# Turning the attention weights by DMA transposes instead of TensorE in a fused decoder layer

## The diff under test

- A row of P is turned by one DMA with transpose, issued by SyncE, straight from P into PT, in all four tiles. TensorE's transposes (T) and the copies out of PSUM (TD on VectorE, TA on ScalarE) are no longer in the plan. The next user of a buffer P (the exponentials two rows later) and the product wait for the transfer's semaphore; the transfer waits for the exponentials (tile 3) or the row scaling (tiles 0 to 2), and for the product that last read its part of PT.
- Bank 4, which held the turned chunks, joins the banks of the fill units.
- SyncE now walks PLAN: its spills, spill loads, stores and loads of x are issued where the plan has the unit that they follow, among the transposes; load_x follows the second transpose after the last store of a tile.
- The pieces of the norms go to the end of their row instead of being cut among its three parts; a Tanh of one element (PT) is added after norm statistics; gate scores (GS) come after the second Q projection instead of after V; and the last rows of tile 3 are ordered differently.

```diff
@@ -210,6 +210,11 @@
     return 0, w, 128 * (s % together(t))
 
 
+def by_dma(t):
+
+    return t in (0, 1, 2, 3)
+
+
 def turns_of(t, s):
     n = row_chunks(t, s)
     return [range(c, min(c + 8, n)) for c in range(0, n, 8)]
@@ -223,7 +228,7 @@
 def with_norm(units, t, li, at, step, rows=True):
 
 
-    pieces = {at: [("LM", t, li)], at + 1: [("LR", t, li)]}
+    pieces = {at: [("LM", t, li)], at + 1: [("LR", t, li)] + [("PT",)] * (t < 3 and (t, li) != (2, 2))}
     for c in range(8):
         pieces.setdefault(at + 2 + c * step, []).append(("LX", t, li, c))
         if rows:
@@ -273,12 +278,14 @@
 
     rows = rows_of(t)
     fill = fill_of(t)
-    weight = [11 if u[0] == "D" else 0 if u[0][0] == "L" else 8 for u in fill]
+    weight = [11 if u[0] == "D" else 0 if u[0][0] == "L" or u[0] == "PT" else 8 for u in fill]
     total = sum(weight)
     done = 0
     out = []
 
     def turned(p, half):
+        if by_dma(t):
+            return []
         if half and len(turns_of(t, p[2])) == 1:
             return []
         return [("T",) + p + (half,), (("TD",) if half == 0 else ("TA",)) + p]
@@ -295,24 +302,31 @@
         return [("OT",) + p] + ([("AO", t, p[1], p[2] // 2)] if p[2] % 2 == 1 else [])
 
     def scaled(p):
-        return [("SC",) + p] if t < 3 else []
+        return [("SC",) + p] + ([("TM",) + p] if by_dma(t) else []) if t < 3 else []
 
     p = pp = None
     for r, (h, s) in enumerate(rows):
         mine = []
-        while fill and (done < total * (r + 1) / len(rows) or fill[0][0][0] == "L"):
+        while fill and (done < total * (r + 1) / len(rows) or fill[0][0][0] == "L" or fill[0][0] == "PT"):
             done += weight.pop(0)
             mine.append(fill.pop(0))
         row = (t, h, s)
+        norms = [u for u in mine if u[0][0] == "L" or u[0] == "PT"]
+        mine = [u for u in mine if u not in norms]
         n = len(mine)
         cuts = (n + 2) // 3, (2 * n + 2) // 3
         if t in (0, 3) and any(u[0] == "D" for u in mine):
             cuts = 0, 1 if t == 0 else 2
-        A, B, C = mine[:cuts[0]], mine[cuts[0]:cuts[1]], mine[cuts[1]:]
+        A, B, C = mine[:cuts[0]], mine[cuts[0]:cuts[1]], mine[cuts[1]:] + norms
         out += [("S",) + row + (0,), ("S",) + row + (1,), ("RM",) + row + (0,), ("RM",) + row + (1,)]
         if t == 3:
             out += A + (turned(p, 0) if p else []) + (product(pp) if pp else []) + [("EX",) + row + (0,), ("EX",) + row + (1,)]
-            out += [("E" if kept_back(u) else "EV",) + u for u in A] + B + (turned(p, 1) if p else []) + (back(pp) if pp else []) + C
+            out += [("TM",) + row] if by_dma(t) else []
+            if r == len(rows) - 1:
+                kept, A2 = [("E",) + u for u in A + B + C if u not in norms], []
+            else:
+                kept, A2 = [], [("E" if kept_back(u) else "EV",) + u for u in A]
+            out += A2 + B + (turned(p, 1) if p else []) + (back(pp) if pp else []) + C
             pp, p = p, row
             continue
         out += A + (product(pp) if pp else []) + [("EX",) + row + (0,), ("EX",) + row + (1,)]
@@ -321,7 +335,7 @@
         out += turned(p, 1) if p else []
         out += (scaled(row) if t > 0 else []) + C
         pp, p = p, row
-    last = [product(pp) + turned(p, 0), back(pp) + turned(p, 1), product(p), back(p)]
+    last = [product(pp) + turned(p, 0), back(pp) + turned(p, 1) + (kept if t == 3 else []), product(p), back(p)]
     return out + fill, last
 
 
@@ -337,7 +351,7 @@
         kqv = [("K", t, h) for h in range(NH)] + [("Q", t, h) for h in range(NH)]
         kqv += [("V", t, i, sp) for i in range(4) for sp in range(2)]
         if t >= 2:
-            kqv.append(("GS", t))
+            kqv.insert(2 * NH + 2, ("GS", t))
         if t > 0:
             kqv = with_norm(kqv, t - 1, 1, 3, 2)
         else:
@@ -349,7 +363,7 @@
         gp = [(k, t, c, u) for (k, c, u) in GP_ORDER]
         tail = []
         for x in last:
-            tail += x + [gp.pop(0)]
+            tail += [gp.pop(0)] + x if t == 3 else x + [gp.pop(0)]
         if t < 3:
             gp = with_norm(gp, t + 1, 0, 0, 2)
         out += tail + gp
@@ -415,7 +429,7 @@
 SIGNALS = ["mm", "silu", "gh", "hid", "resid", "sq", "acc", "lnd", "xc", "msq", "rstd", "xhat", "xbn", "xfn", "kt", "ks", "km", "qv",
            "vva", "vvd", "gsel", "bmax", "negm", "bias", "expp", "psc", "ta", "td", "rec", "dv", "ao", "cvh", "halo_in", "ub",
            "halo_out", "tapa", "tap", "co", "sga", "gy", "mrg", "setup", "cons", "lntab", "xca", "xcd", "xfl", "vecl", "identl", "tril", "pastl"] + \
-          ["xbl%d" % t for t in range(1, NT)] + ["xq%d" % c for c in range(8)] + ["slot%d" % i for i in range(NSLOT)] + \
+          ["xbl%d" % t for t in range(1, NT)] + ["xq%d" % c for c in range(8)] + ["slot%d" % i for i in range(NSLOT)] + ["tm0", "tm1"] + \
           ["spw%d" % c for c in range(8)] + ["rl%d" % c for c in range(8)] + ["st%d" % c for c in range(8)]
 
 
@@ -716,6 +730,9 @@
                     ph, ps = rows_of(t)[r - g]
                     e.wait_ge(*at("ao", t, ph, ps // max(2, g)))
                 for x in range(s - g + 1, s + 1):
+                    if by_dma(t):
+                        e.wait_ge(*at("tm%d" % (x % 2), t, h, x))
+                        continue
                     e.wait_ge(*at("td", t, h, x))
                     if len(turns_of(t, x)) > 1:
                         e.wait_ge(*at("ta", t, h, x))
@@ -786,7 +803,7 @@
                 elif kind == "GS":
                     gate_scores(*x[1:])
                 elif kind == "X":
-                    banks["all"] = {None: [0, 1, 2, 3, 6, 7], 0: [2, 3, 6, 7], 1: [2, 3, 6, 7], 2: [3, 6, 7], 3: [6, 7]}[x[1]]
+                    banks["all"] = {None: [0, 1, 2, 3, 6, 7], 0: [2, 3, 4, 6, 7], 1: [2, 3, 4, 6, 7], 2: [3, 4, 6, 7], 3: [4, 6, 7]}[x[1]]
                 elif kind == "S":
                     scores(*x[1:])
                 elif kind == "T":
@@ -870,7 +887,10 @@
                 e.wait_ge(*at("bias", t, h, s))
                 if r >= 2 and half == 0:
                     ph, ps = rows[r - 2]
-                    e.wait_ge(*at("mm", "T", t, ph, ps, len(turns_of(t, ps)) - 1))
+                    if by_dma(t):
+                        e.wait_ge(*at("tm%d" % (r % 2), t, ph, ps))
+                    else:
+                        e.wait_ge(*at("mm", "T", t, ph, ps, len(turns_of(t, ps)) - 1))
                 for i, (k0, n, blk, part) in enumerate(row_exps(t, s)):
                     if part == half:
                         b = negm[r % 2][:, 0:1] if t < 2 else bias[r % 2][:, blk:blk + 1]
@@ -944,6 +964,8 @@
                     square("D", x[1], x[2], x[3])
                 elif kind == "W":
                     square("W", x[1], 0, x[2])
+                elif kind == "PT":
+                    e.activation(out=epst[:, 1:2], in_=epst[:, 0:1], func=AF.Tanh).then_inc(*sig("lntab"))
                 elif kind == "PL":
                     e.activation(out=epst[:, 1:2], in_=epst[:, 0:1], func=AF.Ln).then_inc(*sig("lntab"))
                 elif kind == "LM":
@@ -1302,10 +1324,24 @@
             def load_x(t):
                 e.dma_start(out=xf[:].rearrange("p (c s) -> p c s", c=8), in_=xTv[:, :, t * T:(t + 1) * T]).then_inc(*landed("xfl", t))
 
-            def spill_out(t):
-                for c in range(8):
-                    e.wait_ge(*at("xfn", t, 0, c))
-                    e.dma_start(out=spill[t][c], in_=norm_row(t, c)).then_inc(*landed("spw%d" % c, t))
+            def spill_out(t, c):
+                e.wait_ge(*at("xfn", t, 0, c))
+                e.dma_start(out=spill[t][c], in_=norm_row(t, c)).then_inc(*landed("spw%d" % c, t))
+
+            def turn(t, h, s):
+                r = 4 * h + s
+                g = together(t)
+                n = row_chunks(t, s)
+                if t == 3:
+                    e.wait_ge(*at("expp", t, h, s, len(row_exps(t, s)) - 1))
+                else:
+                    e.wait_ge(*at("psc", t, h, s))
+
+                last = r - 2 if t == 3 else 4 * h - 5 if t == 0 else r - s % g - 1
+                if s % g == 0 and last >= 0:
+                    ph, ps = rows_of(t)[last]
+                    e.wait_ge(*at("mm", "PV", t, ph, ps))
+                e.dma_start(out=pt(t, h, s, 0, n), in_=P[r % 2][:, 0:128 * n], transpose=True).then_inc(*landed("tm%d" % (r % 2), t, h, s))
 
             def spill_in(t):
                 for c in range(8):
@@ -1316,26 +1352,29 @@
                 e.dma_start(out=xf[:, c * T:(c + 1) * T], in_=xTv[:, c, 0:T]).then_inc(*landed("xq%d" % c))
             e.dma_start(out=vec[:], in_=vecd).then_inc(*landed("vecl"))
             e.dma_start(out=past[:].rearrange("p a b c -> p (a b c)"), in_=cstd[:, 256:320]).then_inc(*landed("pastl"))
-            spill_out(0)
-            for c in range(8):
-                e.wait_ge(*at("spw%d" % c, 0))
-            load_x(1)
-            for t in range(1, NT):
-                e.wait_ge(*at("mm", "D", t, 1, 7, 1))
```

(37 more changed lines are left out.)

## The computation

```python
def reference(x, ...):
    x = layer_norm(ALPHA * x + 0.5 * swiglu(x, ffn1_w_up, ffn1_w_down), ln1_g, ln1_b)
    mix = hybrid_mixer(x, w_in, b_gate, conv_w, conv_b, w_proj_attn, w_proj_conv, w_out)
    x = layer_norm(ALPHA * x + mix, ln2_g, ln2_b)
    return layer_norm(ALPHA * x + 0.5 * swiglu(x, ffn2_w_up, ffn2_w_down), ln3_g, ln3_b)

def hybrid_mixer(x, ...):
    q, k, v, h, g_b, g_c, gates = jnp.split(x @ w_in, SPLITS, axis=-1)
    y_attn = moba_attention(heads(q), heads(k), heads(v)) @ w_proj_attn
    y_conv = (g_b * short_conv(g_c * h, conv_w, conv_b)) @ w_proj_conv
    gate_attn, gate_conv = jnp.split(jax.nn.sigmoid(gates + b_gate), 2, axis=-1)
    return (gate_attn * y_attn + gate_conv * y_conv) @ w_out
```

## Where the time went without the edit

| | |
|---|---|
| time, median of 3 | 1836.33 us |
| time of the profiled execution | 1836.96 us |
| span of its slowest core | 1835.4 us (cores: 1827.3 to 1835.4) |
| granted TensorE clock | 0.991 to 0.994 |
| TensorE busy | 1747.2 us (95%) |
| VectorE busy | 1058.3 us (58%) |
| ScalarE busy | 730.8 us (40%) |
| GpSimd busy (issue of weight panels) | 239.6 us (13%) |
| DMA moved | 270.08 MB, mean 147 GB/s |
| GpSimd's queue q0 | 234.45 MB, 80.3% of 16 engines' span |
| hardware queue q1 | 33.64 MB, 5.9% |
| chain that ended last | PE 84%, DVE 6%, issue 4%, ACT 3%, DMA 3% |

### Profiler output for the unedited kernel

One profiled execution on the slowest core, in us unless ns is written; L12 is line 12 of the kernel. 1 busy time (PEld: TensorE's weight loads), 2 busy tenths in 40 slices (PEclk: granted clock), 3 DMA queues, 4 the chain that ended last, 5 costly groups with the idle time before them and its releaser, 6 DMA issues.

```text
span 1835.4 us, 30672 instructions; the slowest of 8 cores (1827.3 to 1835.4 us)
## 1 busy us (share of the span) xinstructions
PE 1747.2 (95%) x9534; PEld 878.0 (48%) x9712; DVE 1058.3 (58%) x1977; ACT 730.8 (40%) x1571; POOL 239.6 (13%) x456
## 2 busy tenths in 40 slices
PE   6999999999999999999999988999989999899996
PEld 2444544444544444444645544544454555544442
DVE  1135456557555676556767677664666777626345
ACT  1114333344422332253444444435345665523332
POOL 2111111111111111111111110111110000011110
PEclk9999999999999999999999999999999999999998
DMA  9999998899889899999878967979974555589994
GB/s 161 168 169 158 189 174 139 155 200 164 133 137 151 137 172 185 161 199 167 136 121 142 149 110 136 180 131 201 167 119 79 84 93 92 109 147 151 153 171 99
DMA packets 85596, 270.08 MB, mean 147 GB/s; under 512 B 9408, under 2 KB 12480, under 8 KB 85440
## 3 DMA queue, kind: packets, MB, share of 16 engines
q0 software_dynamic: 67056, 234.45, 80.3%
q1 hardware_dynamic: 18384, 33.64, 5.9%
HBM read 485.70 MB, written 16.78 MB: 274 GB/s over the span
## 4 chain that ended last, share of the span: by engine, by line
PE 84%; DVE 6%; issue 4%; ACT 3%; DMA 3%; DVEq 0%; POOL 0%; ACTq 0%; POOLq 0%
PE scr L573 36%; PE pb L573 36%; DMA ring<-wpk 3%; PE pb L704 3%; PE scr L652 2%; PE pb L731 2%; PE scr L686 2%; PE pb L652 1%; ACT P L878 1%; DVE bm L1126 1%; PE scr L625 1%; PE pb L726 1%; PE scr L688 1%; ACT tb L822 0%; DVE tb L977 0%
## 5 line engine op out<-in xcount | busy, mean ns | idle before, releaser
L573 PE MATMUL pb<-xb,ring 128*128 128x512 bf16 x2429 | 569.5, 380 | 13.4 <-DVE tb L977 3.4
L573 PE MATMUL scr<-xb,ring 128*128 128x512 bf16 x2126 | 497.8, 382 | 29.1 <-POOL kmT L1279 13.5
L1265 POOL DMA_DIRECT2D ring<-wpk x440 | 233.8, 532 | 1539.8 <-PE scr L573 562.2
L573 PEld LDWEIGHTS pb<-xb,ring 128*128 128x128 bf16 x2496 | 237.6, 98 | 277.5 <-issue 16.1
L573 PEld LDWEIGHTS scr<-xb,ring 128*128 128x128 bf16 x2176 | 211.0, 98 | 275.6 <-issue 38.2
L573 PE MATMUL pb<-hF,ring 128*128 128x512 bf16 x779 | 178.1, 379 | 1.2
L573 PE MATMUL scr<-hF,ring 128*128 128x512 bf16 x779 | 177.1, 379 | 1.7 <-DVE hF L1208 0.9
L831 ACT ACTIVATE tb<-xf 128x512 f32<-128x512 f32 x80 | 50.5, 632 | 230.2 <-DVE xf L1015 196.5
L573 PEld LDWEIGHTS scr<-hF,ring 128*128 128x128 bf16 x796 | 76.7, 98 | 89.4 <-issue 2.9
L573 PEld LDWEIGHTS pb<-hF,ring 128*128 128x128 bf16 x804 | 77.1, 98 | 86.6
L878 ACT ACTIVATE P<-scr,bias 128x256 bf16<-128x256 f32 (+1 forms) x240 | 89.4, 481 | 72.2 <-DVE bias L1148 64.1
(11 more groups left out here) (145 smaller groups left out, 1841.3 us busy)
## 6 DMA issues: line engine op xcount, KB each, us to landing
ring<-wpk POOLq DMA_DIRECT2D x440, 512.0 KB, 9.9
spill<-xf SPq DMA_DIRECT2D x32, 256.0 KB, 15.9
xf<-xT SPq DMA_DIRECT2D x3, 2048.0 KB, 32.2
hF<-spill SPq DMA_DIRECT2D x24, 256.0 KB, 12.8
outT<-xf SPq DMA_DIRECT2D x24, 256.0 KB, 10.0
xb<-xT POOLq DMA_DIRECT2D x3, 1024.0 KB, 14.9
xf<-xT SPq DMA_DIRECT2D x8, 256.0 KB, 8.4
KT<-spill SPq DMA_DIRECT2D x8, 256.0 KB, 5.3
```

What stands on the lines that cost most here:

```text
L573: ins = e.matmul(pbk[b][:, :], lhsT=w[:, c0:c0 + 128], rhs=rhs(i), start=(opens and i == 0), stop=(closes and i == last), skip_group_check ...
L1265: e.dma_start(out=ring[slot][:], in_=src).then_inc(*landed("slot%d" % slot, gi))
```

## A guess before measuring

TensorE was taken to bound the kernel: 60 us saved in tiles 0 to 2 and 30 in tile 3 gave 1746 us. Adding 20 us of DMA waits gave 1766, range 1730 to 1815.

## Timing with the edit

The edit cost 14.8% of the run time.

The changed kernel takes 2107.31 us (median of three runs, 2093.53 to 2124.73) against 1836.33 us; the ratio is 1.148, with a 95% interval of 1.134 to 1.162. It is slower by about 271 us.

The account below looks back on a forecast made before the run.

Parts of the forecast that it names:

- TensorE is the bound, and the change takes its transposes away: 1088 transposes leave TensorE (92.9 us busy, 12.0 idle): gain 60 us in tiles 0 to 2, 30 in tile 3.
- Tile 3 has a loop of about 7 us a row close behind TensorE: Tile 3, ScalarE's bias wait and exponentials: 7 us a row, 224 us for 32 rows against 260, so 30 counted.
- The give-back on the DMA side: Mostly tiles 0 and 1: waits for weight panels and late turns give back 20 us, 1746 to 1766.
- The way to a slower kernel: Tile 3 rows take 9.5 us against 8.1, 45 more; panels late in tiles 0, 1; about 1890 us; slower: chance 0.13.

## Looking back

### Why the prediction was wrong

The main cause of the measured slowdown: the turns share the 16 DMA engines with the stream of weight panels, land late beside it, and stand in the path of every row. With the panels from the eighth on cut to a sixteenth of their bytes and nothing else touched, the changed kernel took 1772.0 us instead of 2107.3, and the turns landed after 3.4 us in the median instead of 8.7 (at most 8.2 instead of 34.9). They hold the product of their own row and, through the two buffers P, the exponentials two rows later; TensorE stood idle for it (366.8 us of its span against 72.2 with these small panels, span less busy time), and at a granted clock of 0.924 on the slowest core instead of 0.991 or more the work that it did took at least 58 us longer (1756.3 us busy, with 160 of its 8624 matmuls missing from the trace, against 1698.2). A smaller part of the loss is SyncE's one queue: the turn that follows each of the three loads of x there waits behind its 2 MB, which full panels hold up as well (28.2 us to landing against 10.4).

Point by point:

- *TensorE is the bound, and the change takes its transposes away.* Right in kind. The term was too large: 90 us were counted, from 92.9 us of busy time and 12.0 of idle time, and two kernels that differ by the change and both run on small panels differ by 60.1 us. The 92.9 us that the profile gives for the transposes is a union of overlapping instructions whose ends it models, so it overstates what disappears with them.
- *Tile 3 has a loop of about 7 us a row close behind TensorE.* Right: with small panels the 31 steps from the first turn to the last took 222.9 us, 7.2 us each.
- *The give-back on the DMA side is some 20 us.* This is the step that failed. It was sized by mean rates (155 GB/s in a stage, 180 GB/s seen elsewhere), as if a turn needed only room for its bytes; late turns were named, with late panels, but given no price of their own. The loss was 335 us, and it came as late turns (31% of the chain): panels stayed at 2%. A mean rate with room in it says nothing on when one transfer lands that an engine is waiting for.
- *The way to a slower kernel: a turn lands as late as a spill store, 15.9 us, with about 1890 us.* The mechanism, an exponential that waits for the turn two rows back, was the right one and was taken for the less likely one. Its price for tile 3, 45 us, is what the stage there grew by (260 to 305 us), though turns landed after 8.6 us there in the median and not 15.9. Its sum was too small because it put a number on tile 3 alone and saw only late panels elsewhere. Compared with small panels the four tiles lost 64, 74, 101 and 65 us between the issue of their first turn and of their last.

What the 335 us are made of, by one chain of edits (single runs but for the last, whose runs lie 31 us apart; other orders of the edits might share it out otherwise): 94 us for any transfer of these bytes in the path of a row beside full panels (with the turns replaced by plain copies, each row in one piece, the kernel took 1866.3 us; full panels cost the kernel before 5 us too), 82 for pieces of 256 bytes instead of whole rows (with plain copies in such pieces in all tiles it took 1948.0 us), and about 159 for transposing (2107.3 us with the turns). In the first share much is SyncE's queue: of that kernel's chain 77 us are three copies issued right behind the loads of x of 2 MB, which landed with them. The packets show something of the last step. Durations of the 139,392 packets of 256 bytes on SyncE's queue, read from the traces of the slowest cores:

```
                                        median ns  mean ns  over 300 ns  sum over 16 engines, us
turned, full panels (the change)            18       41.6        5041        362.8
copied, full panels, same piece size        18       19.5           0        169.5
turned, small panels                        18       23.3         356        202.7
```

Neither small panels beside the turns nor full panels beside copies do this; turns and full panels together make 5041 packets take over 300 ns, the longest 4441, where the median is 18. SyncE is held up as well: to issue a turn took it 2.8 to 3.4 us in the mean of a core, against 0.7 to 0.8 for a copy in the same pieces and 1.4 for a turn beside small panels. Turns land 10.2 to 11.7 us after the start of their issue in the mean, such copies 8.6 to 9.1, so the longer issue is as large as the whole difference; whether it is the cause of the late landing or follows from the slow packets, no run separates. While a turn and a panel were both under way, the engines moved 141 GB/s in the changed kernel, 173 with plain copies in 256-byte pieces and 184 with whole rows (bytes of the packets that start in those times, over the times). Why a transposing transfer and the panels hold each other up, and whether in the engines or in the memory behind them, no run here shows.

For the size of the pieces the Trainium skill, "DMA: Bandwidth & Descriptors", section "Queues, rings and completion order", has a rule: an engine takes the queues in turn, a packet (several descriptors) at a time. The runs with plain copies fit it in direction: a panel's packet of 4096 bytes takes 324 ns in the median, and while a copy of tile 2 was under way an engine took 20 of them in the mean with small pieces and 15 with whole rows. But the row had 84 pieces per engine in the one kernel and 8 in the other, so a small piece does not let a panel packet pass each time, and that the turn-taking makes up the 82 us is argued, not shown. The Trainium skill, "Advanced Engine Details and Errata", section "X-Bar Transpose (TRN2)", says that transposing transfers are as fast as regular ones. With small panels the trace comes near to that (23.3 ns a packet, against 19.5 for copies beside full panels); beside full panels it doesn't agree (41.6 against 19.5).

### What to carry to other kernels

Before work moves from an engine to the DMA, read what the DMA queues already carry in that stage, and price the new transfer by its landing time under that load, not by its bytes over a mean rate: here turns that need 3.4 us took 8.7 in the median and up to 34.9. If engines wait for it with only two buffers, the late landings set the pace: they cost 335 us, and the work taken off the bounding engine was worth 60. Look also at what goes ahead of it in its own queue: a copy issued behind a load of 2 MB landed only with that load, 22 to 32 us after its issue. A run with the competing traffic cut away tells in one go whether the transfer or its company is at fault; what else got faster in that run has to be read from its trace.

### What the runs showed of the hardware that was not expected

- A transposing transfer and the stream of weight panels (float32 in HBM, bf16 on the chip) slow each other down: the packets of a turn take 41.6 ns in the mean and those of the panels 419.8, against 19.5 and 400.1 with plain copies in the same pieces, and the engines move 141 GB/s instead of 173 while both are under way.
- Copies in pieces of 256 bytes cost the kernel 82 us more than copies of whole rows beside a stream in pieces of 4096 bytes, though a single piece takes 18 ns.
- SyncE's issue of a transposing transfer took 2.8 to 3.4 us in the mean beside the weight panels, at most 21.7 on the slowest core, against 1.4 beside panels of a sixteenth of the bytes and 0.7 to 0.8 for plain copies of the same pieces.
- A copy issued 0.5 to 5.1 us behind a load of 2 MB on the same queue landed 0.2 to 1.1 us after that load, on all eight cores of the kernel in which plain copies of whole rows stand in place of the turns.
- TensorE's granted clock was 0.89 to 0.93 in the stages where it stood idle between rows, against 0.99 in a stage of the changed kernel in which no turn is under way (1490 to 1605 us).
